# Memory attention: bf16 sum of the two exponential halves on VectorE, one ones matmul per unit, numerator first, and another order at the end of the stage

## The chip, the cores and the metric

The kernel runs on the 8 cores of one Trainium2 chip. Each core takes one sequence of the batch (2048 tokens of 1024 channels) through all four layers; the cores exchange nothing. The time is device microseconds (us) of the slowest core.

## The reference

Only the memory attention and what follows it are touched. In every layer a token mixer runs in parallel with a cross-attention of 4 heads into 256 memory tokens; both outputs are concatenated, projected and added to the stream, and then comes the norm of the MLP:

```python
def memory_cross_attention(xq, memn, w_kv, q_g, k_g):
    q = rms_norm(xq.reshape(B, T, XA_HEADS, XA_HEAD_DIM), q_g)
    kv = memn @ w_kv
    k = rms_norm(kv[..., :XA_WIDTH].reshape(B, M, XA_HEADS, XA_HEAD_DIM), k_g)
    v = kv[..., XA_WIDTH:].reshape(B, M, XA_HEADS, XA_HEAD_DIM)
    s = jnp.einsum('bthd,bmhd->bhtm', q, k).astype(jnp.float32) * (XA_HEAD_DIM ** -0.5)
    p = jax.nn.softmax(s, axis=-1).astype(v.dtype)
    return jnp.einsum('bhtm,bmhd->bthd', p, v).reshape(B, T, XA_WIDTH)
...
    x = x + jnp.concatenate([mix, xa], axis=-1) @ w_out
    h2 = rms_norm(x, norm_mlp_g[layer])
    x = x + squared_relu_mlp(h2, mlp_w_up[layer], mlp_w_down[layer])
```

## The kernel before

All activations lie with channels on the partitions and tokens along the free axis: `xT` is the residual stream (f32), `hT` its normed copy (bf16), `mixT` the outputs of mixer and attention, `scr` scratch, `ps` the eight PSUM banks of 128x512 f32. A matmul multiplies a 128x128 block of weights by 512 token columns. The 2048 tokens are four groups `g` of 512. Every engine has its own program, written out in order by hand; semaphores tie them together. `wait_ge(*hold(b, name, key))` is the wait for a PSUM bank: it waits for whoever emptied the bank last.

**Memory attention** works in 16 units `j` = 4 groups x 4 heads per layer, 64 units in all. For a unit: `xa_P_pe` projects the query (8 matmuls); ScalarE squares it (L752); `xa_SS_pe` sums the squares over the 128 channels with a matmul against a matrix of ones (1); ScalarE takes Ln (L760) and Exp (L766) of that for the inverse root; VectorE scales the query (L785); `xa_SC_pe` makes the scores against 256 memory tokens, which are two halves of 128 tokens on the partitions and so two banks (2 matmuls); ScalarE exponentiates both (L772, 128x1024, bf16); `xa_PV_pe` sums them for the denominator (2 matmuls against ones, one per half) and makes the numerator (2 matmuls against `vxa`); ScalarE turns the denominator into its reciprocal by Ln and Exp (L777, L779); VectorE multiplies (L796, in layer 2 L793).

**Layers 0, 1 and 3** do this in a stage of its own behind the mixer, `x_pe`, `x_act`, `x_dve`, `x_pool`. Iteration `j` runs on TensorE: P of unit j, the fill units of table `X_A[j]`, SS of unit j, SC of unit j-1, the fill units of `X_B[j]`, and the denominator and numerator of unit j-1. Fill units are pieces of the output projection: `("m", u)` is 8 matmuls over the mixer's channels (VectorE adds the result to `xT` at L857), `(g, o)` is 4 over the attention's (L883). They alternate between banks 6 and 7. `("n", 0)` and `("n", 1)` are the sums of squares of the MLP norm for groups 0 and 1 (8 ones matmuls, L545); ScalarE follows with Ln (L556) and Exp (L559), and VectorE then writes `hT` in 8 pieces (`nm_h_dve`, L565), in group 0 at the iterations that table `X_H` lists. The squares for these norms come from ScalarE (L522) and GpSimd (L532). Iterations 16 and 17 have no P; after them come the eight `(3, o)` units and then the MLP, whose first matmuls need group 0 of `hT`.

**Layer 2** (the convolution) spreads the same units over the convolution's loop `n`, one unit per two steps. `cv_act` puts L772 behind the three gate functions L1880, L1882, L1884; `cv_dve` has the gate's product at L1934 and the tap weights at L1926.

Of the kernel before, what the change touches and what calls it, by code (L numbers as in the profile page):

```python
# [11 lines left out]
ALU = mybir.AluOpType  # L12
# [167 lines left out]
class Signals:  # L180
# [30 lines left out]
    def at(self, name, key):  # L211
        return self.handle(name), 1 if self.known is None else self.known[name, key]
# [44 lines left out]
def build_pass(vidx, nv, known, ended, order):  # L257
# [215 lines left out]
    def nm_bufs(l, w, g):  # L473
        if w == 0:
            return mx(0, 0, [8, GS], BF16), mx(4, 2048 * (g % 2), [GS], F32)
        if KINDS[l] == 2:
            return sc(20480, [8, GS], BF16), sc(2048 * (g % 2), [GS], F32)
        return sc(16384, [8, GS], BF16), sc(24576 + 2048 * (g % 2), [GS], F32)
# [70 lines left out]
    nm_bank = {}  # L549

    def nm_rs_act(act, l, w, g):
        _, rs = nm_bufs(l, w, g)
        act.wait_ge(*at("pe_nss", (l, w, g)))
        if g > 1:
            act.wait_ge(*at("nh", (l, w, g - 2, 7)))
        act.e.activation(rs, ps[:, nm_bank[l, w, g], :], AF.Ln, bias=CC(C_EPSR), scale=1.0 / D).then_inc(  # L556
            *up("nLn", (l, w, g)))
        act.wait_ge(*at("nLn", (l, w, g)))
        act.e.activation(rs, rs, AF.Exp, scale=-0.5).then_inc(*up("nrs", (l, w, g)))  # L559

# [135 lines left out]
    def xa_bufs(l, j):  # L696
        o = 24064 + 5120 * (j % 2) if KINDS[l] == 2 else 5120 * (j % 3)
        return sc(o, [GS], BF16), sc(o + 1024, [GS], F32), sc(o + 3072, [2, GS], BF16)

    def xa_q(l, j):  # L700
        return xa_bufs(l, j)[0] if KINDS[l] == 2 else mt(8 + j % 4, j // 4)

# [33 lines left out]
    def xa_PV_pe(pe, l, j):  # L736
        g, h = divmod(j, 4)
        _, _, ee = xa_bufs(l, j)
        _, _, _, bn, bd = xa_banks(l, j)
        pe.wait_ge(*hold(bd, "xLd", (l, j)))  # L740
        pe.wait_ge(*hold(bn, "xo", (l, j)))
        pe.wait_ge(*at("xE", (l, j)))
        if j == 0:
            pe.wait_ge(*at("vxa", (l, 1)))
        acc(pe, ps[:, bd, :], [(onesb, ee[:, m, :]) for m in range(2)])
        acc(pe, ps[:, bn, :], [(vxa[:, m, h * 128:(h + 1) * 128], ee[:, m, :]) for m in range(2)]).then_inc(
            *up("pe_xPV", (l, j)))

    def xa_sq_act(act, l, j):
        sq, _, _ = xa_bufs(l, j)  # L750
        act.wait_ge(*at("pe_xP", (l, j)))
        act.e.activation(sq, ps[:, xa_banks(l, j)[0], :], AF.Square).then_inc(*up("xsq", (l, j)))  # L752

    def xa_ln_act(act, l, j):
# [18 lines left out]

    def xa_den_act(act, l, j):
        _, rs, _ = xa_bufs(l, j)
        act.wait_ge(*at("pe_xPV", (l, j)))
        act.e.activation(rs, ps[:, xa_banks(l, j)[4], :], AF.Ln).then_inc(*up("xLd", (l, j)))  # L777
        act.wait_ge(*at("xLd", (l, j)))
        act.e.activation(rs, rs, AF.Exp, scale=-1.0).then_inc(*up("xrd", (l, j)))  # L779

    def xa_q_dve(dve, l, j):
        g, h = divmod(j, 4)
# [690 lines left out]
        X_A[_j], X_B[_j] = [("m", 17 + _j)], [(_g, _o), (_g, _o + 1)]  # L1473
    X_A[13].append(("n", 0))
    X_A[15], X_B[15] = [(2, 0), (2, 1)], [(2, 2), (2, 3)]
    X_A[16], X_B[16] = [(2, 4)], [(2, 5)]
    X_A[17], X_B[17] = [(2, 6), (2, 7)], [("n", 1)]
    X_SQ = {11: (0, 0, 4), 12: (0, 4, 8), 15: (1, 0, 4), 16: (1, 4, 8)}
    X_H = {14: (0, 2), 15: (2, 5), 16: (5, 8)}

    def x_pe(pe, l):
        turn67 = [0]
# [26 lines left out]
    def x_act(act, l):  # L1509
        for j in range(XEND):  # L1510
            if 2 <= j:
                xa_den_act(act, l, j - 2)
            if j < 16:
                if j == 0:
                    act.wait_ge(*(at("hmix", (l, 31)) if KINDS[l] == 0 else at("pe_sTR", (l, 35))))
                xa_sq_act(act, l, j)
            if j in X_SQ:
                g, c0, c1 = X_SQ[j]
                nm_sq_act(act, l, 1, g, range(c0, c1))
            if j < 16:  # L1520
                xa_ln_act(act, l, j)
            if 1 <= j < 17:
                xa_E_act(act, l, j - 1)
            if j < 16:
                xa_ex_act(act, l, j)
            if j == 13:
                nm_rs_act(act, l, 1, 0)
        nm_rs_act(act, l, 1, 1)
        nm_sq_act(act, l, 1, 2)

    def x_dve(dve, l):
        for j in range(XEND):
            if 1 <= j < 17:
                xa_q_dve(dve, l, j - 1)
            if 2 <= j:
                xa_o_dve(dve, l, j - 2)
            for a, o in X_A[j] + X_B[j]:
                if a == "m":
                    opm_dve(dve, l, o)
                elif a != "n":  # L1540
                    opx_dve(dve, l, a, o)
            if j in X_H:
                nm_h_dve(dve, l, 1, 0, range(*X_H[j]))
        for o in range(8):
# [370 lines left out]
    def cv_dve(dve, l):  # L1915
        for n in range(max(NCV, XAEND)):
            j, odd = divmod(n - XA0, 2)
            m = n - LAG + 1
            if 0 <= m < 32:
                c, a = m // 4, 2 * (m % 4)  # L1920
                dve.wait_ge(*at("kt%d" % (c % 2), c))
                if m >= 2:
                    dve.wait_ge(*at("pe_cv", m - 2))
                for k in range(2):
                    kv = cv_kt(c)[:, (a + k) * KROW:(a + k + 1) * KROW].rearrange("p (d q) -> p d q", d=NSH)[:, :, None, :]
                    dve.e.tensor_tensor(cv_wm(m, k), kv.to_broadcast([128, NSH, 16, PH]), blk5, ALU.mult).then_inc(  # L1926
                        *up("cvwm", (m, k)))
            if n < 32:
                c, g = divmod(n, 4)
                dve.wait_ge(*at("gS", n))  # L1930
                dve.wait_ge(*at("pe_glu", n))
                if c >= 2 and g == 0:
                    dve.wait_ge(*at("udw", c - 2))
                dve.e.tensor_tensor(cv_u(c)[:, :, 64 * g:64 * g + 64], ps[:, 0, :].rearrange("k (s p) -> k p s", p=PH),  # L1934
                                    cv_t(n).rearrange("k (s p) -> k p s", p=PH), ALU.mult).then_inc(*up("gu", n))
            if odd and 0 <= j < 16:
                xa_q_dve(dve, l, j)
            if not odd and 0 <= j - 1 < 16:
                xa_o_dve(dve, l, j - 1)
# [325 lines left out]
```

## Time and profile before

| | |
|---|---|
| time, median of 2 runs | 3423.25 us (3423.03 to 3423.46) |
| the profiled execution: time / span of its slowest core | 3422.52 / 3421.0 us |
| spans of the 8 cores | 3414.5 to 3421.0 us |
| PE busy | 3293.4 us (96%), 18866 matmuls |
| DVE / ACT / POOL busy | 1555.9 (45%) / 1774.4 (52%) / 832.3 us (24%) |
| chain that ended last | PE 89%; DVE 5%; issue 3%; ACT 2% |

PE is TensorE, DVE VectorE, ACT ScalarE, POOL GpSimd. A busy PE says little, since the ends of matmuls are modelled; the distance from one start to the next does. A row of a timeline merges a run of equal instructions, and names in brackets how long the engine stood idle before it and what it waited for.

### The profile page before, as it was taken

How to read it: one execution, taken by the hardware profiler on the slowest of the kernel's cores; microseconds unless marked ns; L12 is line 12 of the kernel's file. 1: busy time of each engine (PE TensorE's matmuls, PEld its weight loads, DVE VectorE, ACT ScalarE, POOL GpSimd, SP SyncE). 2: the span in 40 equal slices, each digit the busy share in tenths (PEclk: the TensorE clock that was granted, in tenths of full speed). 3: DMA queues.
4: the chain of work that ended last, by engine and by line, in shares of the span. 5: the costliest groups of instructions: out<-in, count | busy, mean ns of one | idle time of the engine just before them, and what ended most of it. 6: DMA issues, size and time to landing. Idle time of an engine off the chain costs nothing.

```text
span 3421.0 us, 54683 instructions; the slowest of 8 cores (3414.5 to 3421.0 us)
## 1 busy us (share of the span) xinstructions
PE 3293.4 (96%) x18866; PEld 1611.9 (47%) x18866; DVE 1555.9 (45%) x2427; ACT 1774.4 (52%) x2760; POOL 832.3 (24%) x996
## 2 busy tenths in 40 slices
PE   5999999999999999999999979999999999999999
PEld 2666444444454444444445434444456654444444
DVE  4778462114567453122265563221178884521122
ACT  4877453442567454422557665224458874534422
POOL 3888120000322021000220001000058871200000
PEclk9999999999999999999999989999999999999999
DMA  6342123333241114233264504333342121232233
GB/s 148 39 50 33 25 31 54 40 37 47 35 50 14 19 25 56 38 41 40 25 99 113 119 1 56 44 42 40 38 50 39 26 32 25 31 44 37 38 38 111
DMA packets 260921, 160.04 MB, mean 47 GB/s; under 512 B 6832, under 2 KB 249776, under 8 KB 260656
## 3 DMA queue, kind: packets, MB, share of 16 engines
q0 software_dynamic: 226928, 116.24, 27.9%
q1 hardware_dynamic: 33728, 40.31, 3.7%
q8 instruction: 161, 2.64, 0.3%
q14 instruction: 104, 0.85, 0.1%
HBM read 255.98 MB, written 16.78 MB: 80 GB/s over the span
## 4 chain that ended last, share of the span: by engine, by line
PE 89%; DVE 5%; issue 3%; ACT 2%; DMA 0%; POOL 0%; DVEq 0%; ACTq 0%; SPq 0%; POOLq 0%
PE ps L439 85%; PE ps L545 1%; DVE scr L1358 1%; DVE hT L565 1%; PE ps L1589 1%; PE ps L1596 1%; DMA xT<-x 0%; DVE mixT L1377 0%; DVE scr L2075 0%; DVE scr L1365 0%; DVE scr L1382 0%; PE ps L1181 0%; PE ps L449 0%; ACT scr L2044 0%; DVEq L226 0%
## 5 line engine op out<-in xcount | busy, mean ns | idle before, releaser
L439 PE MATMUL ps<-hT,wslot 128*128 128x512 bf16 x6880 | 1533.8, 379 | 9.1 <-DVE scr L1382 6.5
L439 PE MATMUL ps<-mixT,wslot 128*128 128x512 bf16 (+1 forms) x4576 | 1062.6, 381 | 31.6 <-ACT mixT L2059 11.5
L439 PEld LDWEIGHTS ps<-hT,wslot 128*128 128x128 bf16 x6880 | 666.1, 98 | 792.7 <-issue 17.8
L942 DVE TENSOR_TENSOR xT<-ps,xT 128x512 f32<-128x512 f32 x512 | 354.2, 692 | 1218.3 <-PE ps L439 1216.5
L923 ACT ACTIVATE scr<-ps 128x512 f32<-128x512 f32 x512 | 304.9, 595 | 869.4 <-PE ps L439 867.8
L439 PEld LDWEIGHTS ps<-mixT,wslot 128*128 128x128 bf16 x4576 | 448.4, 98 | 575.6 <-issue 51.7
L439 PE MATMUL ps<-scr,wslot 128*128 128x512 bf16 (+1 forms) x1120 | 273.9, 370 | 0.0
L925 ACT ACTIVATE mixT<-scr 128x512 bf16<-128x512 f32 x384 | 241.6, 629 | 35.9 <-ACT scr L923 0.7
L426 POOL DMA_DIRECT2D wslot<-wdn x64 | 56.2, 878 | 788.6 <-PE ps L439 788.6
L426 POOL DMA_DIRECT2D wslot<-wup x64 | 56.5, 882 | 693.6 <-PE ps L439 693.6
L439 PEld LDWEIGHTS ps<-scr,wslot 128*128 128x128 bf16 x1120 | 109.5, 98 | 122.3
L439 PE MATMUL ps<-wslot,hT 128*128 128x128 bf16 x2176 | 135.8, 222 | 11.1 <-ACT scr L1296 10.7
L439 PEld LDWEIGHTS ps<-wslot,hT 128*128 128x128 bf16 x2176 | 127.5, 99 | 13.9 <-issue 13.2
L532 POOL TENSOR_TENSOR scr<-xT 128x512 bf16<-128x512 f32 x68 | 72.8, 1097 | 207.1 <-PE ps L545 107.4
L1358 DVE SCALAR_TENSOR_TENSOR scr<-scr,ps 128x128 f32<-128x128 f32 x240 | 83.4, 347 | 85.8 <-PE ps L439 64.4
L439 PE MATMUL ps<-scr,cstb 128*128 128x512 bf16 x328 | 114.0, 381 | 4.2 <-DVE scr L1325 1.4
L857 DVE TENSOR_TENSOR xT<-ps,xT 128x512 f32<-128x512 f32 x96 | 65.1, 689 | 113.1 <-PE ps L439 113.1
L565 DVE SCALAR_TENSOR_TENSOR hT<-xT,vec,scr 128x512 bf16<-128x512 f32 x128 | 99.9, 849 | 34.5 <-ACT scr L559 34.5
L1334 DVE TENSOR_TENSOR_SCAN scr<-cstb,mixT 128x512 f32<-128x512 bf16 x64 | 115.0, 1798 | 0.3 <-ACT mixT L1292 0.3
L565 DVE SCALAR_TENSOR_TENSOR hT<-xT,vec,mixT 128x512 bf16<-128x512 f32 x128 | 103.4, 845 | 25.5 <-ACT mixT L559 25.5
L1254 ACT ACTIVATE mixT<-ps 128x1024 f32<-128x1024 f32 x64 | 65.6, 1025 | 68.2 <-PE ps L439 68.2
L1413 POOL TENSOR_TENSOR scr<-scr 128x512 bf16<-128x512 bf16 x64 | 96.2, 1503 | 0.7
(170 smaller groups left out, 3340.8 us busy)
## 6 DMA issues: line engine op xcount, KB each, us to landing
wslot<-wup POOLq DMA_DIRECT2D x64, 512.0 KB, 6.1
wslot<-wdn POOLq DMA_DIRECT2D x64, 512.0 KB, 6.0
wslot<-win POOLq DMA_DIRECT2D x53, 512.0 KB, 7.0
wslot<-wout POOLq DMA_DIRECT2D x23, 512.0 KB, 6.0
xT<-x SPq DMA_DIRECT2D x8, 1024.0 KB, 21.3
wslot<-wkv POOLq DMA_DIRECT2D x16, 512.0 KB, 7.4
y<-xT SPq DMA_DIRECT2D x6, 1024.0 KB, 4.2
ud<-scr SPq DMA_DIRECT2D x8, 512.0 KB, 7.2
```

What stands on the lines that cost most here:

```text
L426: pool.e.dma_start(out=wtile(i), in_=wl.view[i]).then_inc(*up("w%d" % wl.slot(i), i, 16))
L439: ins = pe.e.matmul(out, a, b, start=i == 0, stop=i == len(pairs) - 1)
L532: pool.e.tensor_tensor(sq[:, c, :], xT[:, c, gs(g)], xT[:, c, gs(g)], ALU.mult).then_inc(*up("nsqP", (l, w, g, c)))
L565: dve.e.scalar_tensor_tensor(hT[:, c, gs(g)], xT[:, c, gs(g)], V(("nmlp%d" if w else "nmix%d") % l, c), rs, ALU.mult, ALU.mult).then_inc(* ...
L857: dve.e.tensor_tensor(xT[:, o, gs(g)], ps[:, b, :], xT[:, o, gs(g)], ALU.add).then_inc(*up("opm", (l, u)))
L923: act.e.activation(r, ps[:, mlp_bank["up", l, hp, j, g], :], AF.Relu).then_inc(*up("relu", (l, hp, j, g)))
L925: act.e.activation(hid(hp, j)[:, gs(g)], r, AF.Square).then_inc(*up("hid", (l, hp, j, g)))
L942: dve.e.tensor_tensor(xT[:, o, gs(g)], ps[:, mlp_bank["dn", l, hp, o, g], :], xT[:, o, gs(g)], ALU.add).then_inc(*up("dnadd", (l, hp, o, g)))
L1254: act.e.activation(fg, ps[:, BF_:BF_ + 2, :], AF.Exp, scale=-1.0).then_inc(*up("hE1", (l, i)))
L1334: dve.e.tensor_tensor_scan(hg_BB, chm, hg_LF(k), 0.0, ALU.mult, ALU.add).then_inc(*up("hscan", (l, k)))
L1358: dve.e.scalar_tensor_tensor(hg_S[:, (r0 + c + 1) % 8, :], hg_S[:, r0 + c, :], hg_EX(k)["c"][:, c, 1:2], ps[:, BK_, c * 128:(c + 1) * 128] ...
L1413: pool.e.tensor_tensor(qs.rearrange("p (i r t) -> p i r t", r=2, t=64), qe.rearrange("p (i r t) -> p i r t", r=2, t=64), ee[:, :, 0:2][:, ...
```

## The change

- A new VectorE instruction per unit, `xa_es_dve`, adds the two bf16 halves of the exponentials into the unit's `sq` tile (bf16, 128x512).
- `xa_PV_pe` makes the numerator first; behind it a single ones matmul sums the added tile. It waits for the new semaphore `xes`. The reciprocal's Ln now waits for that matmul (`pe_xden`).
- `xa_sq_act` also waits until the denominator matmul has read the tile it will overwrite.
- In iteration 13 the Ln of norm 0 goes ahead of the attention's Ln; its Exp stays behind.
- The tables of the end: `(2, 6)` moves from `X_A[17]` to `X_B[16]`, and the eight pieces of `hT` go to iterations 13, 14, 16 and 17 as 2+2+2+2 (before 14, 15, 16 as 2+3+3).

```diff
@@ xa_PV_pe
-        pe.wait_ge(*hold(bd, "xLd", (l, j)))
         pe.wait_ge(*hold(bn, "xo", (l, j)))
         pe.wait_ge(*at("xE", (l, j)))
...
-        acc(pe, ps[:, bd, :], [(onesb, ee[:, m, :]) for m in range(2)])
         acc(pe, ps[:, bn, :], [(vxa[:, m, h * 128:(h + 1) * 128], ee[:, m, :]) for m in range(2)]).then_inc(
             *up("pe_xPV", (l, j)))
+        pe.wait_ge(*hold(bd, "xLd", (l, j)))
+        pe.wait_ge(*at("xes", (l, j)))
+        acc(pe, ps[:, bd, :], [(onesb, xa_es(l, j))]).then_inc(*up("pe_xden", (l, j)))
@@ xa_sq_act
+        n = 2 if KINDS[l] == 2 else 3
+        if j >= n:
+            act.wait_ge(*at("pe_xden", (l, j - n)))
@@ xa_den_act
-        act.wait_ge(*at("pe_xPV", (l, j)))
+        act.wait_ge(*at("pe_xden", (l, j)))
@@ new
+    def xa_es_dve(dve, l, j):
+        _, _, ee = xa_bufs(l, j)
+        dve.wait_ge(*at("xE", (l, j)))
+        dve.wait_ge(*at("pe_xSS", (l, j)))
+        dve.e.tensor_tensor(xa_es(l, j), ee[:, 0, :], ee[:, 1, :], ALU.add).then_inc(*up("xes", (l, j)))
@@ the tables
-    X_A[16], X_B[16] = [(2, 4)], [(2, 5)]
-    X_A[17], X_B[17] = [(2, 6), (2, 7)], [("n", 1)]
+    X_A[16], X_B[16] = [(2, 4)], [(2, 5), (2, 6)]
+    X_A[17], X_B[17] = [(2, 7)], [("n", 1)]
-    X_H = {14: (0, 2), 15: (2, 5), 16: (5, 8)}
+    X_H = {13: (0, 2), 14: (2, 4), 16: (4, 6), 17: (6, 8)}
@@ x_act
+            if j == 13:
+                nm_ln_act(act, l, 1, 0)
             if j < 16:
                 xa_ln_act(act, l, j)
...
             if j == 13:
-                nm_rs_act(act, l, 1, 0)
+                nm_ex_act(act, l, 1, 0)
@@ x_dve (in cv_dve the same call stands behind L1926 and ahead of L1934)
-            for a, o in X_A[j] + X_B[j]:
+            for n, (a, o) in enumerate(X_A[j] + X_B[j]):
+                if n == len(X_A[j]) and 1 <= j < 17:
+                    xa_es_dve(dve, l, j - 1)
```

**TensorE, one iteration of layer 0's stage.** The names in brackets are the semaphores an instruction waits for; `kxa` marks the scores, `vxa` the numerator, `scr,cstb` a ones matmul. Before:

```order
586 L439 MATMUL ps<-scr,cstb 128x512 [waits s_xLd,s_xsq]
587 L439 MATMUL ps<-mixT,kxa 128x512 [waits s_xq]
588 L439 MATMUL ps<-mixT,kxa 128x512
589 L439 MATMUL ps<-mixT,wslot 128x512 [waits s_opm]
590 L439 MATMUL ps<-mixT,wslot 128x512 x7
591 L439 MATMUL ps<-scr,cstb 128x512 [waits s_xLn,s_xo,s_xE]
592 L439 MATMUL ps<-scr,cstb 128x512
593 L439 MATMUL ps<-scr,vxa 128x512 x2
```

and in the changed kernel:

```order
589 L439 MATMUL ps<-mixT,wslot 128x512 [waits s_opm]
590 L439 MATMUL ps<-mixT,wslot 128x512 x7
591 L439 MATMUL ps<-scr,vxa 128x512 [waits s_xo,s_xE]
592 L439 MATMUL ps<-scr,vxa 128x512
593 L439 MATMUL ps<-scr,cstb 128x512 [waits s_xLn,s_xes]
```

One matmul is gone, and the wait for VectorE's sum stands two matmuls behind the wait for the exponentials.

**VectorE, iterations 14 to 17 of layer 0's stage.** L785 is the scaled query, L796 the attention's output, L883 the add of a `(g, o)` unit, L565 a piece of `hT`. Before:

```order
397 L785 TENSOR_TENSOR mixT<-ps,scr 128x512 [waits s_xrs]
398 L796 TENSOR_TENSOR mixT<-ps,scr 128x512 [waits s_xrd]
399 L883 TENSOR_TENSOR xT<-ps,xT 128x512 [waits s_pe_opx] x4
400 L565 SCALAR_TENSOR_TENSOR hT<-xT,vec,scr 128x512 x3
401 L785 TENSOR_TENSOR mixT<-ps,scr 128x512 [waits s_xrs]
402 L796 TENSOR_TENSOR mixT<-ps,scr 128x512 [waits s_xrd]
```

and in the changed kernel, where the same lines are L805, L816, L903, L572 and the new sum is L799:

```order
416 L805 TENSOR_TENSOR mixT<-ps,scr 128x512 [waits s_xrs]
417 L816 TENSOR_TENSOR mixT<-ps,scr 128x512 [waits s_xrd]
418 L903 TENSOR_TENSOR xT<-ps,xT 128x512 [waits s_pe_opx] x2
419 L799 TENSOR_TENSOR scr<-scr 128x512 [waits s_xE,s_pe_xSS]
420 L903 TENSOR_TENSOR xT<-ps,xT 128x512 [waits s_pe_opx] x2
421 L805 TENSOR_TENSOR mixT<-ps,scr 128x512 [waits s_xrs]
422 L816 TENSOR_TENSOR mixT<-ps,scr 128x512 [waits s_xrd]
```

Between the adds of iteration 15 and the scaled query of unit 15 there were three pieces of `hT`; now there are none, and one sum stands among the adds.

**ScalarE, iteration 13 of layer 0's stage.** Before, L556 is the norm's Ln, L760 the attention's:

```order
439 L752 ACTIVATE scr<-ps 128x512 [waits s_pe_xP]
440 L760 ACTIVATE scr<-ps,cst 128x512 [waits s_pe_xSS,s_xo]
441 L772 ACTIVATE scr<-ps 128x1024 [waits s_pe_xSC]
442 L766 ACTIVATE scr<-scr 128x512 [waits s_xLn]
443 L556 ACTIVATE scr<-ps,cst 128x512 [waits s_pe_nss]
```

and in the changed kernel (L560 is the norm's Ln, L774 the attention's, L786 the exponentials):

```order
439 L766 ACTIVATE scr<-ps 128x512 [waits s_pe_xP]
440 L560 ACTIVATE scr<-ps,cst 128x512 [waits s_pe_nss]
441 L774 ACTIVATE scr<-ps,cst 128x512 [waits s_pe_xSS,s_xo]
442 L786 ACTIVATE scr<-ps 128x1024 [waits s_pe_xSC]
443 L780 ACTIVATE scr<-scr 128x512 [waits s_xLn]
```

The norm's Ln moved from behind three instructions to the place ahead of them.

## Rows read from the trace of the kernel before

**Rows 1.** Waits of PE: engine line, what for, us, times, longest

```profile
PE ps L439 <- DVE mixT L785: 9.8, 3, 3.3
...
PE ps L439 <- ACT scr L556: 5.1, 3, 1.7
...
PE ps L545 <- DVE xT L883: 3.5, 3, 1.6
```

**Rows 2.** Timeline of PE, one iteration of layer 0's stage (start us, us)

```profile
427.63 0.38 PE L439 MATMUL ps<-scr,cstb 128*128 128x512 bf16 x1
...
428.28 1.89 PE L439 MATMUL ps<-mixT,wslot 128*128 128x512 bf16 x8
430.00 0.59 PE L439 MATMUL ps<-scr,cstb 128*128 128x512 bf16 x2
...
430.87 1.89 PE L439 MATMUL ps<-hT,wslot 128*128 128x512 bf16 x8
```

**Rows 3.** Timeline of ACT, the same iteration

```profile
428.16 0.69 ACT L760 ACTIVATE scr<-ps,cst 128x512 f32<-128x512 f32 x1 [1.40 <-PE ps L439]
428.75 1.02 ACT L772 ACTIVATE scr<-ps 128x1024 bf16<-128x1024 f32 x1
```

**Rows 4.** Timeline of PE, ends of the three stages

```profile
450.94 1.89 PE L439 MATMUL ps<-hT,wslot 128*128 128x512 bf16 x8
...
459.49 1.02 PE L439 MATMUL ps<-mixT,wslot 128*128 128x512 bf16 x4 [1.70 <-ACT scr L556]
...
467.91 1.89 PE L439 MATMUL ps<-hT,wslot 128*128 128x512 bf16 x8
...
478.88 0.59 PE L439 MATMUL ps<-mixT,kxa 128*128 128x512 bf16 x2 [3.25 <-DVE mixT L785]
...
486.54 7.07 PE L439 MATMUL ps<-mixT,wslot 128*128 128x512 bf16 x32
...
1238.33 1.89 PE L439 MATMUL ps<-hT,wslot 128*128 128x512 bf16 x8
...
1275.66 7.30 PE L439 MATMUL ps<-mixT,wslot 128*128 128x512 bf16 x32
...
2927.72 1.89 PE L439 MATMUL ps<-hT,wslot 128*128 128x512 bf16 x8
...
2964.49 7.07 PE L439 MATMUL ps<-mixT,wslot 128*128 128x512 bf16 x32
```

**Rows 5.** Layer 1: stretch, length, busy PE PEld DVE ACT POOL, granted clock, DMA

```profile
1256.00:1276.00 20.00, 16.18 (x62) 6.41 (x61) 14.55 (x21) 8.80 (x15) 5.90 (x6) 0.83 0.36 46
```

**Rows 6.** Timeline of DVE and POOL at the end of layer 0's stage

```profile
474.62 3.52 DVE L565 SCALAR_TENSOR_TENSOR hT<-xT,vec,scr 128x512 bf16<-128x512 f32 x3
478.06 0.68 DVE L785 TENSOR_TENSOR mixT<-ps,scr 128x512 bf16<-128x512 f32 x1
```

```profile
471.23 5.02 POOL L532 TENSOR_TENSOR scr<-xT 128x512 bf16<-128x512 f32 x5
```

**Rows 7.** Instructions writing hT, 474 to 484 us (ns min/median/max)

```profile
L565 DVE SCALAR_TENSOR_TENSOR hT<-xT,vec,scr x6: 737/743/2195, 474.6 to 482.4; 128x512 bf16<-128x512 f32 x6
```

**Rows 8.** Groups of DVE by form (xcount, busy us, mean ns, idle before)

```profile
L1934 DVE TENSOR_TENSOR scr<-ps,scr 128x512 bf16<-128x512 f32 x32 | 34.5, 1078 | 56.7 <-ACT scr L1884 54.8 <-PE ps L439 1.9
...
L1740 DVE TENSOR_TENSOR mixT<-ps,mixT 128x256 bf16<-128x256 f32 x64 | 27.2, 425 | 6.7
...
L2077 DVE TENSOR_TENSOR scr<-scr 128x512 f32<-128x512 f32 x32 | 22.2, 692 | 3.3
```

**Rows 9.** Timelines of layer 2: ACT, DVE, then PE

```profile
1773.80 0.63 ACT L1884 ACTIVATE scr<-scr 128x512 f32<-128x512 f32 x1
...
1779.10 1.01 ACT L772 ACTIVATE scr<-ps 128x1024 bf16<-128x1024 f32 x1
```

```profile
1774.60 1.07 DVE L1934 TENSOR_TENSOR scr<-ps,scr 128x512 bf16<-128x512 f32 x1 [1.75 <-ACT scr L1884]
```

```profile
1780.25 0.59 PE L439 MATMUL ps<-scr,cstb 128*128 128x512 bf16 x2
```

More of the change, by code:

```diff
@@ L551, in nm_rs_act, with nm_ln_act @@
     def nm_rs_act(act, l, w, g):
+        nm_ln_act(act, l, w, g)
+        nm_ex_act(act, l, w, g)
+    def nm_ln_act(act, l, w, g):
         _, rs = nm_bufs(l, w, g)
@@ L557, in nm_rs_act, with nm_ex_act @@
             *up("nLn", (l, w, g)))
+    def nm_ex_act(act, l, w, g):
+        _, rs = nm_bufs(l, w, g)
         act.wait_ge(*at("nLn", (l, w, g)))
@@ L698, in xa_bufs, with xa_es @@
         return sc(o, [GS], BF16), sc(o + 1024, [GS], F32), sc(o + 3072, [2, GS], BF16)
+    def xa_es(l, j):
+        return xa_bufs(l, j)[0]
     def xa_q(l, j):
@@ L1927, in cv_dve @@
                         *up("cvwm", (m, k)))
+            if not odd and 0 <= j - 1 < 16:
+                xa_es_dve(dve, l, j - 1)
             if n < 32:
```

## The prediction

> **What bounds the kernel now.** I read the page first: PE is busy for 96% of the span and is 89% of the chain that ended last, so a matmul less on TensorE is time saved, if nothing new makes TensorE wait. How much a matmul is worth shows in TensorE's timeline of one iteration of the attention stage [rows 2]: from the fill's start at 428.28 to the denominator's at 430.00 lie 8 matmuls in 1.72 us, and from there to the next iteration at 430.87 lie 4 in 0.87, so a 128x512 matmul costs 0.216 us from start to start (the 0.38 printed for one is its length in the pipeline). The iteration is dense: 31 matmuls (8 + 8 + 1 + 2 + 8 + 4) without an idle time. Then the waits [rows 1]: TensorE waits three times, once per stage of layers 0, 1 and 3, for the scaled query L785 (9.8 us), three times for the norm's Ln L556 (5.1 us) and three times for an add L883 (3.5 us). All of them lie in the last five iterations [rows 4]. There the stage is far from dense, and everything before it is.
>
> **Part 1: 64 matmuls go, 64 sums come.** One ones matmul less per unit is at most 64 x 0.216 = 13.8 us. The price is a new chain: exponentials end, VectorE adds, TensorE sums. Every link comes from a row.
>
> - From the end of an ACT instruction to a VectorE instruction that has two semaphores to wait for: L1884 ends at 1773.80 + 0.63 = 1774.43 and L1934 starts at 1774.60 [rows 9], so 0.17 us. The new sum waits for two as well.
> - The sum itself is not in this trace: 128x512, two bf16 inputs from SBUF, bf16 out. The nearest form is the f32 add of the same shape, SBUF to SBUF, 692 ns (L2077); 256 elements take 425 ns (L1740) [rows 8]. If the engine takes two bf16 elements at a time, 512 of them cost as 256 do. From below I bound it with 0.35 us (half of 0.69), from above with 0.69. I take 0.42, since nothing but the pair of bf16 values separates it from L1740's count of steps.
> - From the end of a VectorE instruction to the matmul: L785 ends at 478.06 + 0.68 = 478.74 [rows 6] and TensorE starts at 478.88 [rows 4], so 0.14 us.
>
> The Trainium skill, "VectorE: DVE Perf Modes", section "The perf-mode tier table", says that tensor_tensor on bf16 in SBUF runs at twice the rate, and that a PSUM operand or f32 does not. By its formula (half of 512 elements plus 151 cycles at 0.96 GHz) the sum would take 424 ns, an estimate from that page; it agrees with the value that I take, and no row of before shows the case itself.
>
> So the ones matmul can start 0.17 + 0.42 + 0.14 = 0.73 us behind the end of the exponentials. In the stages the exponentials end at 428.75 + 1.02 = 429.77 [rows 3]; the fill ends at 430.00, the two numerator matmuls, now first, end at 430.43, and the sum is ready for TensorE at 430.50. The numerator covers all but 0.07 us; I take 0.06 (the rows are rounded). Of each unit 0.216 - 0.06 = 0.156 us is left. Units 0 to 11 of three stages: 36 x 0.156 = **5.6 us**. If the sum takes 0.35 nothing is left uncovered (7.8 us); if it takes 0.69 the gap is 0.33 and each unit loses 0.11 (4 us lost).
>
> In layer 2 the cover is thinner, because there TensorE already waits for the exponentials: they end at 1780.11, and the denominator starts at 1780.25 [rows 9]. The numerator will start there and end at 1780.68, the sum is ready at 1780.84: 0.16 uncovered, 0.05 saved, times 16 = **0.9 us** (0.69: 3.4 lost; 0.35: 2.0 saved).
>
> What is queued behind the sum on VectorE: in the stages the add of the second fill, whose matmuls end about 0.3 us later anyway and whose bank is asked for only 8 or more matmuls on; in layer 2 the gate product L1934, which moves by about 1.2 us, while the next matmuls of its bank stand a whole projection, a gate and more away. ScalarE's additional wait in `xa_sq_act` is for a matmul of an iteration or more ago. I cost these at nothing; if that cover went, it would show as PE waits for L903 or, in layer 2, for the gate product. The Ln of the denominator waits for a matmul that ends as early as before or earlier.
>
> **Part 2: the end of the stage.** From P of unit 13 to the first `(3, o)` unit [rows 4]: 486.54 - 450.94 = 35.60 us in layer 0, 1275.66 - 1238.33 = 37.33 in layer 1, 2964.49 - 2927.72 = 36.77 in layer 3, together 109.7. It holds 39 + 31 + 31 + 14 + 16 = 131 matmuls, dense 28.3 us. The layers differ because after the 3.25 us wait the granted clock fell: in layer 1 the stretch shows 0.83 [rows 5], in which a part runs at 1.2 instead of 2.4 GHz. Now the new order, in us from the start of P of each iteration, with 127 matmuls (27.4 us dense):
>
> - Iteration 13: the second unit of the fill waits for the norm's Ln because it takes that bank (1.70 us of idle time, [rows 4]). The ones sums end at +5.18, the norm's Ln now runs at once, from about +5.45, and the attention's Ln and exponentials follow, each 0.58 later [rows 3], ending at +7.6. The fill is not held up; the numerator waits until +7.8 (was due +7.55) and the denominator until +8.35. Iteration 13 takes 8.6 us, of which 8.2 are its 38 matmuls.
> - Iteration 14: two pieces of `hT` now run on VectorE before the query of unit 13, which is finished at about +2.9 and needed at +3.67. 6.5 us.
> - Iteration 15: GpSimd squares group 1 from 471.23 to 476.25 [rows 6], that is +3.3 to +8.3 behind P of unit 15 (467.91, [rows 4]). The sum of unit 14 wants to start at about +5.75, in the middle. How VectorE fares there is shown by L565, also an instruction with two SBUF tensor inputs: the first of three took 2195 ns instead of 743 [rows 7] and ended only after the last square. So the sum ends somewhere from +6.2 (no conflict) to +7.7; I take +7.0. Behind it on VectorE come two adds at 0.60 a start, then the query of unit 15, ending near +8.9, with TensorE starting its scores at +9.0. Before that were also three pieces of `hT` (3.52 us [rows 6]), which are gone.
> - From those scores: 2 + 8 matmuls (the fill of 16 is now 8 long and covers the exponentials, 0.69 + 1.02 us behind the scores), 3 for unit 15, `(2, 7)` 4, norm 8, with one wait of 0.17 for a bank: 5.6 us. The attention's last output is ready about when `(3, 0)` asks for it. So iterations 15 to 17 take 14.6 us.
>
> 8.6 + 6.5 + 14.6 = 29.7 per layer, 89.1 in three, and 109.7 - 89.1 = **20.6 us** saved, 2.6 of them matmuls (12 x 0.216) and the rest waits and half clock. The last pieces of `hT` end some 4 us before the MLP asks for them.
>
> **Sum.** 5.6 + 0.9 + 20.6 = 27.1 us off the span of 3421.0. The execution's own time is 3422.52 and the median of the runs 3423.25, 0.7 above; I take it off the median: 3396 us.
>
> **The rivals.**
>
> - *The sum runs at one element per step* (0.69 us, as L2077 [rows 8]). For it: the trace has no bf16 pair. Against it: L1740's rate is the usual one and nothing in the shape forbids pairs. Stages lose 4, layer 2 loses 3.4, the end still saves 20.6 less 9 units x 0.27 = 18.2: 3412 us.
> - *GpSimd shuts the sum of unit 14 out until its last square* (+8.3, sum ends +8.6). For it: the 2195 ns of [rows 7]. Against it: the wait there began later in the run of squares. The scores of unit 15 then start at +10.5, 1.5 us later per layer: 3401 us. The Trainium skill, "SBUF — State Buffer", section "SBUF: two separate sides", says that the port pair shared by VectorE and GpSimd is an exclusive lock for a whole instruction. By that rule the sum waits for one square, up to 1.0 us, or for more if it loses the turn; the trace agrees with a wait of more than one.
> - *The new end moves the stall instead of removing it*: the query of unit 13 or an add behind it comes late, because pieces of `hT` now stand in iterations 13 and 14. It has 0.7 us of room there. If the end gives only half, 3406 us.
> - *Slower*: the sum costs as much as the dearest add of its shape, 1.08 us (L1934 [rows 8]). Each uncovered gap grows by 0.66: 36 units lose 0.50 each (18.2), layer 2 0.60 each (9.7), and the end's gain shrinks to 14.7: +13 us, 3436 us. It decides from about 0.86 us a sum on (61 units, 27.1 / 61 = 0.44 above 0.42). Against it: that row reads and writes with strides, the sum does not.
> - That the change does nothing is excluded by the dense rows: a matmul less in [rows 2] must show, unless covered by the first rival.
>
> **How the numbers follow.** Forecast 0.60 (3391 to 3401), one element per step 0.15, end half 0.08, shut out 0.12, slower 0.05. The range takes in the forecast, the lock and half the end, and reaches short of the 3412 case: 3388 to 3410. Two per cent are 68 us, about what a measurement of this kernel can tell from no change; no case comes near it on either side.
>
> **What would show it.** Right: L799 at about 420 ns, its ones matmul 0.14 us behind it, an iteration of 6.53 us in place of 6.69 [rows 2]; no wait for the norm's Ln in iteration 13; waits for L805 below 1.5 us; granted clock 1.0 at the end of layer 1's stage; 64 matmuls less. Wrong: L799 at 690 ns or more, PE waits for L799 of 0.3 us, or a wait for L805 of 2 us and more in iteration 16.

## The result, and the profile after

The changed kernel takes 3407.95 us (median of 11 runs) against 3423.52 us (10 runs): a ratio of 0.9954, 95% interval 0.9943 to 0.9965. That is 15.6 us less, and not the 27 of the forecast; 3396 was named, with a range of 3388 to 3410. (Some executions on this chip run with a lower granted clock on one die; the ratios and the times of the experiments leave them out, the two medians here count them and are 3407.8 and 3423.4 without them, and where a profiled execution below is one of them the rows shown lie outside the disturbed stretch.) The profiled execution of after takes 3408.43 us, its slowest core spans 3406.8, its eight cores 3399.0 to 3406.8.

To see where the time went I cut each core's span at TensorE's own marks: the first scores of a stage, the norm's first and second sums of squares (L545), and the last scores of layer 2. Medians over the eight cores, us:

| stretch | before | after | difference |
|---|---|---|---|
| first scores to norm 0, layers 0, 1, 3 | 83.53, 83.53, 83.53 | 81.63, 82.03, 81.98 | -4.95 |
| norm 0 to norm 1, layers 0, 1, 3 | 30.43, 31.62, 31.55 | 27.23, 27.37, 27.10 | -11.9 |
| layer 2, first to last scores | 179.03 | 178.63 | -0.4 |
| everything else | | | +2.2 |
| span | 3417.83 | 3402.83 | -15.0 |

In "everything else" one stretch stands out, from layer 2's last scores to layer 3's first: its cores differ among themselves by up to 9 us within one execution (899.25 to 908.31 in after), and its median by 1.8 between two executions of one and the same kernel (`unit14_ones` and `unit14_again` below). The stretch ahead of the first scores differs by 2.6 between the same two. Differences of 2 us in these stretches say nothing about the change.

The page of after, its busy times and its chain:

```profile
PE 3265.0 (96%) x18478; PEld 1600.5 (47%) x18802; DVE 1578.9 (46%) x2491; ACT 1774.2 (52%) x2760; POOL 835.9 (25%) x996
...
PE 87%; DVE 5%; issue 4%; ACT 2%; DMA 1%; POOL 0%; DVEq 0%; another core or an unknown queue 0%; ACTq 0%; SPq 0%; POOLq 0%
```

TensorE is still the bound. Its waits, in the columns of [rows 1]:

```profile
PE ps L439 <- DVE scr L799: 7.8, 5, 2.4
...
PE ps L439 <- DVE scr L805: 2.1, 3, 0.8
...
PE ps L439 <- DVE xT L903: 0.9, 3, 0.5
```

Of the 18.4 us of waits in [rows 1] 0.9 are left: none for the norm's Ln, none for the scaled query, short ones for an add (now L903). The three for `scr` L805 all lie in layer 2, where before waits for the same query, `scr` L785, four times and 2.9 us. In place of the waits of [rows 1] stands one for the new sum, 2.4 us in each stage.

**The dense part.** One iteration of layer 0's stage on TensorE, which answers to [rows 2], with VectorE and ScalarE beside it:

```profile
424.37 0.38 PE L439 MATMUL ps<-scr,cstb 128*128 128x512 bf16 x1
...
426.74 0.59 PE L439 MATMUL ps<-scr,vxa 128*128 128x512 bf16 x2
427.46 1.89 PE L439 MATMUL ps<-hT,wslot 128*128 128x512 bf16 x8
...
430.91 0.38 PE L439 MATMUL ps<-scr,cstb 128*128 128x512 bf16 x1
...
433.28 0.59 PE L439 MATMUL ps<-scr,vxa 128*128 128x512 bf16 x2
433.79 0.38 PE L439 MATMUL ps<-scr,cstb 128*128 128x512 bf16 x1
```

```profile
426.67 0.43 DVE L799 TENSOR_TENSOR scr<-scr 128x512 bf16<-128x512 bf16 x1 [1.34 <-ACT scr L786]
```

```profile
425.49 1.02 ACT L786 ACTIVATE scr<-ps 128x1024 bf16<-128x1024 f32 x1
```

From one ones matmul for SS to the next lie 430.91 - 424.37 = 6.54 us, forecast 6.53. The exponentials end at 426.51, the sum starts 0.16 us later and takes 0.43; the record of its own ones matmul is missing here, and in the next iteration it starts at 433.79, 0.51 behind the numerator, of which two matmuls are 0.43. So 0.08 us stay uncovered (forecast 0.06).

**The end of the stage.** TensorE in layer 0, which answers to [rows 4]: P of units 13, 14 and 15, then the numerator of unit 14 and what follows.

```profile
447.08 1.89 PE L439 MATMUL ps<-hT,wslot 128*128 128x512 bf16 x8
...
455.66 1.89 PE L439 MATMUL ps<-hT,wslot 128*128 128x512 bf16 x8
...
462.20 1.89 PE L439 MATMUL ps<-hT,wslot 128*128 128x512 bf16 x8
...
468.03 0.59 PE L439 MATMUL ps<-scr,vxa 128*128 128x512 bf16 x2
470.98 0.38 PE L439 MATMUL ps<-scr,cstb 128*128 128x512 bf16 x1 [2.36 <-DVE scr L799]
471.58 1.87 PE L439 MATMUL ps<-mixT,wslot 128*128 128x512 bf16 x4 [0.22 <-DVE xT L903]
473.24 1.06 PE L439 MATMUL ps<-mixT,kxa 128*128 128x512 bf16 x2
474.09 2.32 PE L439 MATMUL ps<-mixT,wslot 128*128 128x512 bf16 x7
476.25 0.59 PE L439 MATMUL ps<-scr,vxa 128*128 128x512 bf16 x2
...
479.49 1.67 PE L439 MATMUL ps<-mixT,wslot 128*128 128x512 bf16 x7
```

Iteration 13 takes 8.58 us and iteration 14 takes 6.54, as forecast (8.6 and 6.5). From P of unit 15 to the first `(3, o)` unit it is 17.29 us where 14.6 were forecast. The wait is one for the sum of unit 14; VectorE and GpSimd show what holds it:

```profile
467.96 2.88 DVE L799 TENSOR_TENSOR scr<-scr 128x512 bf16<-128x512 bf16 x1 [1.20 <-ACT scr L786]
470.76 1.27 DVE L903 TENSOR_TENSOR xT<-ps,xT 128x512 f32<-128x512 f32 x2
```

```profile
465.53 5.02 POOL L532 TENSOR_TENSOR scr<-xT 128x512 bf16<-128x512 f32 x5
```

The sum starts 2.4 us into GpSimd's five squares and ends only at 470.84, behind the last of them (470.55): 2.88 us instead of 0.43, and 8.64 behind P of unit 15. After the wait the distances between matmuls double: the four of 471.58 take 1.66 us to the next start, where four in the dense part take 0.86. That is the lower of the two levels of the clock, 1.2 in place of 2.4 GHz. How the 64 sums spread (ns min/median/max), and the granted clock over the 20 us of layer 0's end:

```profile
L799 DVE TENSOR_TENSOR scr<-scr x64: 424/426/2886, 370.9 to 2945.6; 128x512 bf16<-128x512 bf16 x64
```

```profile
462.00:482.00 20.00, 17.36 (x72) 0.91 0.46 52
```

### The profile page after: what moved, and what is told of

Read it like the earlier page. It is cut to its first block, busy times and chain, and to the rows that moved or that the text cites. A ratio compares the mean times of both kernels' runs of the same rounds, so it can differ in the third digit from the quotient of the medians.

```text
span 3406.8 us, 54487 instructions; the slowest of 8 cores (3399.0 to 3406.8 us)
## 1 busy us (share of the span) xinstructions
PE 3265.0 (96%) x18478; PEld 1600.5 (47%) x18802; DVE 1578.9 (46%) x2491; ACT 1774.2 (52%) x2760; POOL 835.9 (25%) x996
## 4 chain that ended last, share of the span: by engine, by line
PE 87%; DVE 5%; issue 4%; ACT 2%; DMA 1%; POOL 0%; DVEq 0%; another core or an unknown queue 0%; ACTq 0%; SPq 0%; POOLq 0%
PE ps L439 83%; PE ps L545 1%; DVE scr L1378 1%; PE ps L1613 1%; PE ps L1620 1%; DVE scr L2101 0%; DMA xT<-x 0%; DVE scr L1402 0%; DVE hT L572 0%; DVE mixT L1397 0%; DVE scr L1385 0%; PE ps L1201 0%; DMA wslot<-wup 0%; PE ps L449 0%; DMA wslot<-wkv 0%
## 5 line engine op out<-in xcount | busy, mean ns | idle before, releaser
L439 PE MATMUL ps<-hT,wslot 128*128 128x512 bf16 x6703 | 1512.6, 379 | 22.5 <-DVE scr L1402 7.3
L439 PE MATMUL ps<-mixT,wslot 128*128 128x512 bf16 (+1 forms) x4488 | 1057.4, 381 | 32.7 <-ACT mixT L2085 11.5
L572 DVE SCALAR_TENSOR_TENSOR hT<-xT,vec,scr 128x512 bf16<-128x512 f32 x128 | 98.7, 836 | 35.6 <-ACT scr L566 35.6
L572 DVE SCALAR_TENSOR_TENSOR hT<-xT,vec,mixT 128x512 bf16<-128x512 f32 x128 | 103.3, 844 | 25.0 <-ACT mixT L566 25.0
L439 PE MATMUL ps<-scr,cstb 128*128 128x512 bf16 x245 | 92.7, 380 | 10.3 <-DVE scr L799 7.3
```

Source lines behind the costliest of these rows:

```text
L439: ins = pe.e.matmul(out, a, b, start=i == 0, stop=i == len(pairs) - 1)
L572: dve.e.scalar_tensor_tensor(hT[:, c, gs(g)], xT[:, c, gs(g)], V(("nmlp%d" if w else "nmix%d") % l, c), rs, ALU.mult, ALU.mult).then_inc(* ...
```

## The experiments

My theory for the missing 11.5 us: the sum of unit 14 alone, shut out by GpSimd's squares, costs its own delay and then some half clock. The rivals: the reordered end is worth less than its parts were costed at; or the sums cost more than they give everywhere. The stretches below are medians over the cores, for layers 0, 1 and 3, as in the table above.

**The reordered end without the sum.** Before, with the new tables and the norm's Ln first:

```diff
-    X_A[16], X_B[16] = [(2, 4)], [(2, 5)]
-    X_A[17], X_B[17] = [(2, 6), (2, 7)], [("n", 1)]
+    X_A[16], X_B[16] = [(2, 4)], [(2, 5), (2, 6)]
+    X_A[17], X_B[17] = [(2, 7)], [("n", 1)]
-    X_H = {14: (0, 2), 15: (2, 5), 16: (5, 8)}
+    X_H = {13: (0, 2), 14: (2, 4), 16: (4, 6), 17: (6, 8)}
@@ x_act, iteration 13: nm_ln_act of norm 0 ahead of xa_ln_act
```

> The kernel before with the reordered end alone (tables, hT pieces, the norm's Ln ahead), two ones matmuls per unit, denominator first, no sums on VectorE. Theory A: there is no sum to be shut out, so the end gives what was forecast for it: 24.6 us between the two norms in place of 30.4 to 31.6, no wait of PE over 1.5 us there, nothing saved in the other iterations (6.69 us each): time about 3404 us, faster than the whole change. Rival B (the order itself is to blame): 27.5 to 28 us between the norms, time about 3412 us.

Measured: 3402.64 us, ratio 0.9942 (0.9919 to 0.9964). Norm 0 to norm 1 takes 24.26, 24.43, 24.26 us, 20.6 less than before in three layers; first scores to norm 0 stays at 83.53. This half of the change alone is worth at least as much as the whole change: 20.6 us in these stretches, against 17.3 in the table above.

**The sum without the reordered end.** After, with the same lines turned back.

> The changed kernel with the old end (old tables, old hT pieces, the norm's Ln and Exp together behind the attention's). Theory A: each dense iteration 6.54 us, units 0 to 11 of three layers give 5 us and layer 2 gives 0.4; at the end the sum of unit 14 is shut out until the last square, and the two adds and three hT pieces behind it run later still, so the scores of unit 15 start near 12.7 us behind P of unit 15 (10.97 before): the ends lose about 1 us a layer, time about 3421 us. Rival B (sum harmless): the ends give their 4 matmuls each, time about 3415 us.

Measured: 3423.68 us, ratio 1.0004 (0.9992 to 1.0015). The stages' first part takes 81.63, 82.02, 81.98 us, as in after, but norm 0 to norm 1 takes 32.78, 32.95, 33.06, up from 30.43, 31.62, 31.55. What the sums give in the dense part they lose at the end, 1.3 to 2.4 us a layer where about 1 was expected. Its TensorE shows two waits where before has one (core 0):

```profile
473.96 0.38 PE L439 MATMUL ps<-scr,cstb 128*128 128x512 bf16 x1 [2.36 <-DVE scr L799]
474.56 1.02 PE L439 MATMUL ps<-mixT,wslot 128*128 128x512 bf16 x4 [0.23 <-DVE xT L903]
477.74 1.01 PE L439 MATMUL ps<-mixT,kxa 128*128 128x512 bf16 x2 [2.16 <-DVE mixT L805]
```

The scores of unit 15 start 12.56 us behind its P (465.18), where 12.7 was expected.

**No sum for unit 14.** After, but in layers 0, 1 and 3 this one unit keeps its two ones matmuls and VectorE adds nothing for it:

```diff
+    def two_ones(l, j):
+        return KINDS[l] != 2 and j == 14
@@ xa_PV_pe
+        if two_ones(l, j):
+            acc(pe, ps[:, bd, :], [(onesb, ee[:, m, :]) for m in range(2)]).then_inc(*up("pe_xden", (l, j)))
+            return
@@ xa_es_dve
+        if two_ones(l, j):
+            return
```

> The changed kernel, but in layers 0, 1 and 3 unit 14 alone keeps two ones matmuls over the halves and has no sum on VectorE. Theory A (GpSimd's five squares shut the sum of unit 14 out, 2.4 us per layer, and the stretch at half clock behind it comes of that wait): no PE wait over 0.5 us for the denominator of unit 14, the stretch from the norm's sums of group 0 to those of group 1 falls from 27.3 us (median over the cores) to 24.6, granted clock 1.0 there, time about 3400 us. Rival B (the new order of the hT pieces and the banks costs the rest of the missing gain): that stretch stays at 26.5 us or more, time 3406 to 3408 us.

Measured: 3393.51 us, ratio to before 0.9916 (0.9894 to 0.9939). It beats both kernels. Norm 0 to norm 1 takes 23.84, 24.12, 23.84 us (24.6 was expected), 9.9 less than after in three layers, for three matmuls more. TensorE at the end of layer 0 (core 0) stands against the rows of after:

```profile
463.72 1.89 PE L439 MATMUL ps<-hT,wslot 128*128 128x512 bf16 x8
...
469.55 0.59 PE L439 MATMUL ps<-scr,vxa 128*128 128x512 bf16 x2
469.98 0.59 PE L439 MATMUL ps<-scr,cstb 128*128 128x512 bf16 x2
470.41 1.03 PE L439 MATMUL ps<-mixT,wslot 128*128 128x512 bf16 x4
471.27 0.59 PE L439 MATMUL ps<-mixT,kxa 128*128 128x512 bf16 x2
471.71 1.03 PE L439 MATMUL ps<-mixT,wslot 128*128 128x512 bf16 x4
473.53 1.02 PE L439 MATMUL ps<-mixT,wslot 128*128 128x512 bf16 x4 [0.80 <-DVE xT L911]
...
477.63 2.54 PE L439 MATMUL ps<-mixT,wslot 128*128 128x512 bf16 x11
```

```profile
462.00:482.00 20.00, 19.20 (x90) 1.00 0.45 52
```

From P of unit 15 to `(3, 0)` it is 13.91 us, and the clock stays at 1.00. The 3.38 us to after's 17.29 are made up so: the ones matmul starts 2.95 behind the numerator instead of 0.43 (+2.52); there is one ones matmul less (-0.22); a bank wait, printed as 0.22, comes in and puts 0.39 between two starts (+0.39); the next 14 matmuls take 4.67 us instead of 3.01 (+1.66: 1.66 for 0.86, 0.85 for 0.43, 2.16 for the 1.72 of eight dense ones); and the bank wait printed as 0.80, 0.97 between two starts, disappears beneath (-0.97).

The same kernel again, beside `add_first` below:

> unit14_ones once more, beside add_first: 3391.5 to 3396 us, and 14 us (0.41%) under the changed kernel as before.

Measured: 3393.94 to 3398.14 us, two of four above the 3396 expected, ratio 0.9898 (0.9848 to 0.9947); norm 0 to norm 1 23.84, 24.12, 23.84. The stretches repeat to 0.01 us. The time lies 10 to 14 us under after's: 9.9 are shown in the ends, 1.1 in the units and layer 2 (below), and what is left lies outside the stages, most of it ahead of layer 3 and ahead of the first stage, where two executions of this one kernel differ by 1.8 and 2.6.

**The squares wait instead.** After, with GpSimd held back until the sum is done; all 64 sums stay:

```diff
@@ x_pool
+            if j == 15:
+                pool.wait_ge(*at("xes", (l, 14)))
```

> The changed kernel, but GpSimd starts its squares of group 1 only when the sum of unit 14 is done (one more wait in iteration 15). Theory A: the sum of unit 14 takes 0.43 us; the squares run about 3 us later and now cover the start of the sum of unit 15, which they hold up by up to 1.3 us, 0.9 of it seen by PE; the stretch between the two norms 25.4 us, time about 3402 us. Rival B: the stretch stays at 26.5 us or more and the time at 3406 to 3408 us.

Measured: 3398.54 us, ratio 0.9947 (0.9912 to 0.9982; five times lie at 3397.2 to 3398.7 us, two at 3415.7 and 3426.5). Norm 0 to norm 1 takes 24.04, 24.32, 24.04 us, less than the 25.4 expected, because the sum of unit 15 is hardly held up. The longest sum is now 0.76 us:

```profile
L799 DVE TENSOR_TENSOR scr<-scr x64: 424/426/760, 369.9 to 2932.6; 128x512 bf16<-128x512 bf16 x64
```

```profile
471.14 0.76 DVE L799 TENSOR_TENSOR scr<-scr 128x512 bf16<-128x512 bf16 x1 [0.50 <-ACT scr L786]
```

```profile
467.58 5.21 POOL L532 TENSOR_TENSOR scr<-xT 128x512 bf16<-128x512 f32 x5 [3.14 <-DVE scr L799]
```

Two different ways of parting the sum of unit 14 from the squares give the same 3.1 to 3.4 us per layer. That settles the cause: neither the reordered end nor the sums as such, but these two instructions side by side.

The same trace shows that a sum inside the squares need not wait for the last of them. The sum of unit 15 starts 3.56 us into the five squares and is done at 471.90, 0.9 us before they end, on every core and in all three stages. It lost 0.33 us; the sum of unit 14 in after, which starts 2.43 us into them, lost 2.45.

**Each part of the end undone alone**, on top of `unit14_ones`; in these three only the stretches are compared. First the norm's Ln back behind the attention's Ln and exponentials:

```diff
@@ x_act, ahead of the attention's Ln
-            if j == 13:
-                nm_ln_act(act, l, 1, 0)
@@ x_act, behind the exponentials
             if j == 13:
-                nm_ex_act(act, l, 1, 0)
+                nm_rs_act(act, l, 1, 0)
```

> unit14_ones, with the norm's Ln in iteration 13 back behind the attention's Ln and exponentials, where it stood in the kernel before; nothing else. A (the Ln's place is worth what the wait of rows 1 showed, 1.7 us, less the 0.2 the numerator waits now): TensorE waits about 1.7 us for the norm's Ln again, and from norm 0 to norm 1 (median over the cores) takes 25.3 us a layer in place of 23.84. B (that slack is absorbed by what follows, since the later stall is what sets the end): 24.1 us or less.

Measured: 25.33, 25.61, 25.33 us, so 1.49 a layer. The wait of [rows 4] is back to the hundredth (core 0):

```profile
457.35 1.02 PE L439 MATMUL ps<-mixT,wslot 128*128 128x512 bf16 x4 [1.70 <-ACT scr L560]
458.21 0.59 PE L439 MATMUL ps<-scr,vxa 128*128 128x512 bf16 x2
```

Behind this wait the four matmuls take 0.86 us, so the clock stays up.

Then the fill unit `(2, 6)` back in iteration 17:

```diff
-    X_A[16], X_B[16] = [(2, 4)], [(2, 5), (2, 6)]
-    X_A[17], X_B[17] = [(2, 7)], [("n", 1)]
+    X_A[16], X_B[16] = [(2, 4)], [(2, 5)]
+    X_A[17], X_B[17] = [(2, 6), (2, 7)], [("n", 1)]
```

> unit14_ones, with the second fill unit of iteration 16 moved back to iteration 17, where it stood in the kernel before; nothing else. A (iteration 16's fill covers the exponentials): TensorE waits for the exponentials of unit 15 (0.6 us or more) and then for a bank before norm 1, as in rows 1 (1.6 us at the most), and norm 0 to norm 1 takes 25.5 to 26 us a layer in place of 23.84. B (only a reorder of full work): 24.1 us or less.

Measured: 25.54, 25.82, 25.82 us, 1.7 to 2.0 a layer, with both waits that were named: 1.05 us for the exponentials and 1.33 for the bank ahead of norm 1.

```profile
472.37 0.38 PE L439 MATMUL ps<-scr,vxa 128*128 128x512 bf16 x1 [1.05 <-ACT scr L792]
...
476.19 1.89 PE L545 MATMUL ps<-scr,cstb 128*128 128x512 bf16 x8 [1.33 <-DVE xT L911]
```

Last the pieces of `hT` back in iterations 14 to 16:

```diff
-    X_H = {13: (0, 2), 14: (2, 4), 16: (4, 6), 17: (6, 8)}
+    X_H = {14: (0, 2), 15: (2, 5), 16: (5, 8)}
```

> unit14_ones, with the eight pieces of hT back in iterations 14, 15 and 16 as 2+3+3, as in the kernel before; nothing else. A (the pieces were what made the query of unit 15 late): the pieces meet GpSimd's squares, the scores of unit 15 start about 10.9 us behind P of unit 15 in place of 6.3, the granted clock falls after that wait, and norm 0 to norm 1 takes 27 to 28 us a layer in place of 23.84. B (without a sum beside the squares the pieces cost only their own length): under 25.5 us.

Measured: 26.56, 27.94, 26.57 us, so 2.7, 3.8 and 2.7 a layer (27 to 28 were expected; two layers fall 0.4 short). The wait for the scaled query is back (core 0), and behind it matmuls at twice their distance: 0.80 us from two scores to the next start, dense 0.43.

```profile
471.68 1.01 PE L439 MATMUL ps<-mixT,kxa 128*128 128x512 bf16 x2 [3.26 <-DVE mixT L813]
472.48 1.91 PE L439 MATMUL ps<-mixT,wslot 128*128 128x512 bf16 x4
```

The scores start 10.98 us behind P of unit 15 (460.70), where 10.9 was written down. In layer 0 the clock falls on cores 0 and 5 alone (27.74 and 27.62 us between the norms) and stays up on the other six (26.54 to 26.56) behind the same wait; so the medians of two layers fall short of 27. The three parts undone add up to 1.49 + 1.8 + 3.1 = 6.4 us a layer; from before to `unit14_ones` it is 7.3, and about three ones matmuls (0.65) lie in between.

**The numerator behind the sum.** `unit14_ones` with the ones matmul ahead of the numerator (unit 14, with its two ones matmuls, in the same order), and the reciprocal's Ln behind both:

```diff
@@ xa_PV_pe
+        pe.wait_ge(*hold(bd, "xLd", (l, j)))
+        pe.wait_ge(*at("xes", (l, j)))
+        acc(pe, ps[:, bd, :], [(onesb, xa_es(l, j))]).then_inc(*up("pe_xden", (l, j)))
         pe.wait_ge(*hold(bn, "xo", (l, j)))
         pe.wait_ge(*at("xE", (l, j)))
         acc(pe, ps[:, bn, :], [(vxa...) for m in range(2)]).then_inc(*up("pe_xPV", (l, j)))
...
@@ xa_den_act
         act.wait_ge(*at("pe_xden", (l, j)))
+        act.wait_ge(*at("pe_xPV", (l, j)))
```

> unit14_ones, with the ones matmul of the sum ahead of the two numerator matmuls, as the order was in the kernel before; nothing else. A (the numerator covers the sum): each dense iteration waits 0.49 us for the sum, 0.43 us more than now; from the first scores to norm 0 takes 86.8 us in place of 81.63, layer 2's units 185 us in place of 178.3, norm 0 to norm 1 about 1 us more, and the time is about 3420 us, the gain nearly gone. B (TensorE has slack elsewhere in the iteration): under 83 us in each stage and under 3400 us.

Measured: 3420.75 us, ratio 0.9994 (0.9983 to 1.0006): the gain is gone. First scores to norm 0 takes 86.89, 86.89, 86.85 us, layer 2's units 184.48, norm 0 to norm 1 24.71. TensorE now waits for nearly every sum (core 0: all in all, then one iteration):

```profile
PE ps L439 <- DVE scr L808: 26.5, 58, 1.0
```

```profile
424.20 0.38 PE L439 MATMUL ps<-scr,cstb 128*128 128x512 bf16 x1 [0.34 <-DVE scr L808]
...
431.17 0.38 PE L439 MATMUL ps<-scr,cstb 128*128 128x512 bf16 x1 [0.34 <-DVE scr L808]
```

The iteration is 6.97 us long, 0.43 more than in after.

So it is the order of two lines that makes a sum on VectorE profitable here.

**One more step.** `unit14_ones`, with the output of unit 14 behind the first fill's add on VectorE in iteration 16:

```diff
@@ x_dve
-            if 2 <= j:
+            if 2 <= j and j != 16:
                 xa_o_dve(dve, l, j - 2)
...
                     opx_dve(dve, l, a, o)
+                if j == 16 and n == 0:
+                    xa_o_dve(dve, l, 14)
```

> unit14_ones, with the output of unit 14 on VectorE in iteration 16 put behind the first fill's add, since that add waits there for nothing but the output ahead of it (0.98 us idle for the reciprocal) while TensorE waits 0.80 us for the add's bank. A (the wait is set by the order on VectorE): the bank comes free 0.8 us or more earlier, the wait goes, and norm 0 to norm 1 takes 23.1 to 23.4 us a layer in place of 23.84: 1.5 to 2 us in all, 3392 us. B (the exponentials of unit 15, which end right behind, set the end anyway): 23.8 us a layer, no change.

Measured: norm 0 to norm 1 23.57, 23.85, 23.57 us, 0.27 a layer less, 0.8 in all, about half of what theory A gave it; 3391.74 and 3395.00 us against 3393.94 to 3398.14 for `unit14_again` beside it, too small a step for the whole time to show. The wait of 0.80 is gone as expected, and another for the next bank comes up behind it (core 0):

```profile
472.55 1.89 PE L439 MATMUL ps<-mixT,wslot 128*128 128x512 bf16 x7
474.41 0.59 PE L439 MATMUL ps<-scr,vxa 128*128 128x512 bf16 x2
475.01 0.38 PE L439 MATMUL ps<-scr,cstb 128*128 128x512 bf16 x1
475.61 1.02 PE L439 MATMUL ps<-mixT,wslot 128*128 128x512 bf16 x4 [0.23 <-DVE xT L911]
```

The numerator starts 1.86 us behind the fill's start where eight dense matmuls take 1.72, and its ones matmul 0.60 behind it in place of 0.43: the exponentials of unit 15 and its sum are the next limit. Neither theory's number was met: A named the wait that goes, B what sets the end behind it.

## Why the prediction was right and wrong

- **A matmul less per unit, 5.6 us.** Right. The iteration is 6.54 us, the sum 0.426, VectorE starts 0.16 after the exponentials, 0.08 stays uncovered. The kernels in which unit 14 keeps its two matmuls show 83.53 - 81.63 = 1.90 a stage, 5.7 in three. After shows 4.95, because in layers 1 and 3 one sum starts 0.35 us late, 0.52 behind the exponentials instead of 0.16 (last section).
- **Layer 2, 0.9 us.** 0.76 in `unit14_ones`, whose layer 2 has the same instructions, 0.4 in after, again with some 0.35 us lost somewhere. The sign of this small term held.
- **Nothing queued behind the sum costs anything.** Right in the dense part of the stages: no wait of TensorE for L903 or L805 there.
- **Iterations 13 and 14, 8.6 and 6.5.** Measured 8.58 and 6.54. The rival that the new end moves the stall because pieces of `hT` make a query late fell; `end_only` alone gives the 20.6 us that I had for the ends, with all ones matmuls still in them. Only 18.0 of my 20.6 stood for the order (2.6 were matmuls), so I had the order 2.6 us too low.
- **Iterations 15 to 17, 14.6.** Measured 17.29. This is the step that failed: "So the sum ends somewhere from +6.2 (no conflict) to +7.7; I take +7.0." It ended at +8.64, outside even that range. I had read [rows 7] as a delay of 1.45 us that I could shorten because "the wait there began later in the run of squares". That reason did not hold: the sum came earlier in the run (2.6 us ahead of its end, L565 1.6) and was held longer, until the last square was done, on every core and in all three stages. It was no rule either that I could have carried over, since in `squares_wait` a sum 1.65 us ahead of the end waits 0.33 us. What the rows allowed was a range up to the end of the squares, +8.6, and I stopped it at +7.7.
- **The second half of the same step** was the clock. [Rows 5] showed it falling after a wait of 3.25 us, and I wrote "granted clock 1.0 at the end of layer 1's stage". It is 0.91 there (1245 to 1265 us), and in layer 0 it fell behind the wait of 2.36 us, which cost 1.66 us. So the rival "GpSimd shuts the sum of unit 14 out until its last square", to which I gave 0.12, had the mechanism and the end of the sum right (+8.6), but priced it at 1.5 us a layer over the forecast; layer 0 shows 17.29 - 14.6 = 2.7.
- **The account.** The ends gave 11.9 of 20.6 us, 8.7 short; the late sums took 0.7 and layer 2 gave 0.5 less. 3396 + 9.9 = 3405.9; the last 2 us lie in "everything else" and stay unexplained. Against a kernel without the conflict the loss is larger, 9.9 us in the ends, because `unit14_ones` needs only 13.91 us in layer 0 where I had 14.6.
- **The range.** 3407.95 lies in it by luck: its upper part was kept for "the end gives only half" (3406), a rival that fell, and the rival with the right mechanism stood at 3401.
- The Trainium skill, "SBUF — State Buffer", section "SBUF: two separate sides", tells of an exclusive lock for a whole instruction. By one turn of it the sum would have waited up to 1.0 us. In after it waited 2.45 us, the rest of one square and two more; in `squares_wait` the sum of unit 15 waited 0.33 us, within one turn. The Trainium skill, "VectorE: DVE Perf Modes", section "The perf-mode tier table", has tensor_tensor on bf16 in SBUF at twice the rate, and the estimate of 424 ns worked out from that page meets the trace's 424 to 426 ns.

## What to carry to other kernels

An instruction with two SBUF inputs on VectorE that becomes ready inside a run of GpSimd instructions should be costed with both outcomes seen here, at most the rest of one instruction (0.33 us here) and the rest of the run (2.45 us), and a wait of TensorE of the length seen here (2.36 us, 3.26 us) with half-clock matmuls as a possible addition. Before work is moved from the bounding engine to another, ask unit by unit whether it pays: here one unit of 16 cost the end 3.3 us a layer, 9.9 us in the ends beside the 15.6 that the whole change brought. And put something that doesn't need the new result between producer and consumer: two numerator matmuls are all that keeps the sum from costing what it saves.

## What was not expected of the hardware

- VectorE's sum waited for the rest of one square of GpSimd and for two more, in all three stages (2877, 2876 and 2886 ns). Yet the two can also take turns: in after, at 479.79, two pieces of `hT` start just ahead of GpSimd's next five squares, and both engines are slowed, neither shut out:

```profile
479.79 2.19 DVE L572 SCALAR_TENSOR_TENSOR hT<-xT,vec,scr 128x512 bf16<-128x512 f32 x2
```

```profile
479.86 6.01 POOL L532 TENSOR_TENSOR scr<-xT 128x512 bf16<-128x512 f32 x5 [9.31 <-PE ps L545]
```

  The five squares take 6.01 us there instead of 5.02. Starting first is not what decides: the pieces of `hT` that start 1.44 us into after's third run of squares (493.69, five squares in 6.38 us) take turns with them too. Nor is the kind of instruction, since the sum of unit 15 in `squares_wait` got in after one square. What does decide stays open.
- The granted clock did not follow the length of a wait alone. On core 0 it fell directly behind 2.36 us in after, but in `sum_only` the four matmuls behind the same wait take 1.02 us, as dense ones do, and only those behind a second wait of 2.16 us take their double. It fell behind 3.26 us in `pieces_old`, there on two of eight cores of layer 0, and not behind 1.70 in `ln_behind`; in before the scores behind a wait of 3.25 [rows 4] are as short as dense ones (0.59 for two).
- In after, in one iteration each of layers 1 and 3, the sum starts 0.35 us late though nothing that it waits for is late, and TensorE waits 0.26 us more:

```profile
1215.12 0.43 DVE L799 TENSOR_TENSOR scr<-scr 128x512 bf16<-128x512 bf16 x1 [1.69 <-ACT scr L786]
```

  In the 8 us around it the core moves a single packet, on a queue for instructions. That VectorE waits for its own code there is possible, but not shown. `sum_only` and `squares_wait`, which also have all 64 sums, take 82.0 us for these stretches as after does; the kernels with three sums less take 81.6 to 81.7.
